# Memory keys and values in the first FFN, and a reordered attention stage, in an eight-core encoder layer

### What is the reference?

```python
def mem_kv(mem, g, wk, wv):                      # 256 memory tokens of the prompt stream
    m = rms_norm(mem, g)
    return m @ wk, m @ wv                        # both are also outputs

def mem_attend(h, k, v, wq, wo):                 # 4 heads of 256
    q = h @ wq
    s = einsum('bthd,bmhd->bhtm', q, k) * (256 ** -0.5)
    o = einsum('bhtm,bmhd->bthd', softmax(s), v)
    return o @ wo

def encoder_layer(x, conv_buf, s0, mk, mv, lb, w):
    x = x + 0.5 * swiglu(rms_norm(x), ...)       # first FFN, 1024 -> 2816 -> 1024
    z = rms_norm(x) @ w_in
    y_conv = conv_group(...)                     # 512 channels, causal width 31
    y_hgrn = hgrn_group(...)                     # gated recurrence, RMSNorm, output gate
    x = x + concatenate([y_conv, y_hgrn]) @ w_out
    x = x + mem_attend(rms_norm(x), mk, mv, wq, wo)
    x = x + 0.5 * swiglu(rms_norm(x), ...)       # second FFN
    return x                                     # then a final RMSNorm
```

### What was edited?

Memory norm, keys and values move from the attention stage into the first FFN's second and third weight group, one step (`MSTEP`) after the up projection of a given unit, in the bank that the FFN's transposes used. GpSimd's queue loads wk and then wv into one buffer, the second after the fourth product. The prompt stream's keys are now transposed from the rows instead of being multiplied a second time; keys and values go to DRAM in bf16 and come back when attention starts. Attention's instruction order is written anew on all engines: output projection of one row group between the softmax tiles of the next, q of the group after next behind them, three shared banks for q, output projection and probabilities times values, two pairs of banks for scores, and the copies of the attention output on VectorE instead of ScalarE. In HGRN the transposes of y stand later in a slot. Some semaphores are merged, with the same meaning.

```diff
+        MSTEP = {(1, 0, 1): ("m", 0), (1, 1, 1): ("m", 1), (1, 1, 3): ("kv", 0), (1, 2, 1): ("kv", 1), (1, 2, 3): ("kt", 0),
+                 (1, 3, 1): ("kv", 2), (1, 3, 3): ("kv", 3), (2, 0, 1): ("kt", 1), (2, 1, 1): ("kv", 4), (2, 1, 3): ("kv", 5),
+                 (2, 2, 1): ("kv", 6), (2, 2, 3): ("kv", 7)}
...
# GpSimd, first FFN, in the loop over weight groups
+                    if gi == 1 and p == 0:
+                        e.dma_start(out=wkv[:], in_=wk_d.rearrange("(k p) f -> p k f", p=128)).then_inc(l_wkv, 16)
+                        rstds("mem", 0, 2)
+
+                        w.wait_ge(s_kv, 4)
+                        e.dma_start(out=wkv[:], in_=wv_d.rearrange("(k p) f -> p k f", p=128)).then_inc(l_wkv, 16)
...
# GpSimd, attention
-            e.dma_start(out=wkv[:], in_=wk_d.rearrange("(k p) f -> p k f", p=128)).then_inc(l_wk, 16)
-            rstds("mem", 0, 2)
+            e.dma_start(out=wq[:], in_=wq_d.rearrange("(k p) f -> p k f", p=128)).then_inc(l_wq, 16)
             rstds("attn", 0, 4)
...
             for i in range(2):
                 if i == 1:
+                    rstds("attn", 4, 8)
+                    e.dma_start(out=wo[:], in_=wo_d.rearrange("(k p) f -> p k f", p=128)).then_inc(l_wo, 16)
+                    rstds("attn", 8, 12)
                     w.wait_ge(s_cT, 2)
                 e.dma_start(out=ktm[:], in_=ck_in[i].rearrange("(t p) d -> p t d", p=128)).then_inc(l_ck, 16)
+                e.dma_start(out=Vt[1 + i][:], in_=cv_in[i].rearrange("(t p) d -> p t d", p=128)).then_inc(l_cv, 16)
+            rstds("attn", 12, NT)
...
# SyncE, attention
             gain("attn", n_xattn)
+            w.wait_ge(t_KT, 16)
+            w.wait_ge(t_kvb, 32)
+            e.dma_start(out=KT[0][:], in_=kt_dram).then_inc(l_KV, 16)
+            e.dma_start(out=Vt[0][:], in_=v_dram).then_inc(l_KV, 16)
...
# TensorE, first FFN, one memory step
+            def memory_step(kind, i):
...
+                    w.wait_ge(l_wkv, 16 if i < 4 else 32)
+                    w.wait_ge(s_xTc, NB["mem"] + 2)
+                    w.wait_ge(s_kvo, i)
+                    w.wait_ge(s_kvb, i)
+                    w.wait_ge(s_KTm, min(2, i // 2))
+                    mt, dh = i % 4 // 2, i % 2
+                    for k in range(KC):
+                        mm = e.matmul(mB, lhsT=mnT[:, k, mt * 128:(mt + 1) * 128], rhs=wkv[:, k, dh * 512:(dh + 1) * 512],
+                                      start=(k == 0), stop=(k == KC - 1))
+                    mm.then_inc(s_kv, 1)
...
# TensorE, HGRN, one slot
                     if two:
                         head("zq", i)
+                        head("zq", i + 1)
+                        rows_proj("g", q + 1)
+                    elif nxt:
+                        rows_proj("v", q + 1)
+                    chunk_state(q, 1)
                     if q >= 1:
                         y_transposes(q - 1)
                     if two:
-                        head("zq", i + 1)
-                    elif nxt:
                         rows_proj("v", q + 1)
...
+                    outs(q)
+                    if q >= 1:
                         out_proj(q - 1, 0)
                         out_proj(q - 1, 1)
...
# TensorE, attention: order of the new pipeline
+                for gi in range(1, 5):
+                    ns = len(segs_of(gi))
+                    for si in range(4):
+                        if si < ns:
+                            scores(gi, si)
+                        o_proj(gi - 1, si)
+                        if 4 * gi + 4 + si < NT:
+                            x_transposes(4 * gi + 4 + si)
+                        if gi <= 2 and si < 2:
+                            key_transposes(gi - 1, si)
+                        if 1 <= si < ns:
+                            p_transposes(gi, si - 1)
+                    if gi < 4:
+                        q_proj(gi + 1, 0)
+                        q_proj(gi + 1, 1)
+                    p_transposes(gi, ns - 1)
+                    if gi < 4:
+                        for c in range(2, 8):
+                            q_proj(gi + 1, c)
+                    for c in range(8):
+                        p_v(gi, c)
+                o_proj(4, 0)
```

More of the change, by code:

```diff
@@ L120, in build_nc @@
                 ))
-                yb = [sb(ph, f"yb{i}_{tag}", [128, D], F32) for i in range(4)]
+                if tag == "f1":
+                    wkv = sb(ph, "wkv", [128, KC, D], BF16)
+                    memt = sb(ph, "memt", [128, D], F32)
+                    kvo = memt
+                    mnT = sb(ph, "mnT", [128, KC, NMEM], BF16)
+                    kvb = sb(ph, "kvb", [128, D], BF16)
+                    KTm = sb(ph, "KTm", [128, KC, NMEM], BF16)
+                    mT = ffn_mem[0][6]
+                    mB = mT[:, :].bitcast(F32)
+                else:
+                    yb = [sb(ph, f"yb{i}", [128, D], F32) for i in range(4)]
         with ExitStack() as mph:
@@ L347, in build_nc, with abank @@
         SEG0 = [0, 4, 8, 12, 16]
+        MSTEP = {(1, 0, 1): ("m", 0), (1, 1, 1): ("m", 1), (1, 1, 3): ("kv", 0), (1, 2, 1): ("kv", 1), (1, 2, 3): ("kt", 0),
+                 (1, 3, 1): ("kv", 2), (1, 3, 3): ("kv", 3), (2, 0, 1): ("kt", 1), (2, 1, 1): ("kv", 4), (2, 1, 3): ("kv", 5),
+                 (2, 2, 1): ("kv", 6), (2, 2, 3): ("kv", 7)}
+        AORD = [("q", c) for c in range(8)]
+        for g_ in range(5):
+            if g_ >= 1:
+                AORD += [("o", 8 * g_ - 8 + i) for i in range(8)]
+            if g_ < 4:
+                AORD += [("q", 8 * g_ + 8 + c) for c in range(8)]
+            AORD += [("pv", 8 * g_ + c) for c in range(8)]
+        AORD += [("o", 32), ("o", 33)]
+        AAT = {use: n for n, use in enumerate(AORD)}
+        ATORD = [("x", t) for t in range(8)] + [("p", i) for i in range(4)]
+        for g_ in range(1, 5):
+            for i_ in range(4):
+                ATORD += [("x", 4 * g_ + 4 + i_)] if 4 * g_ + 4 + i_ < NT else []
+                ATORD += [("k", 2 * g_ - 2 + i_)] if g_ <= 2 and i_ < 2 else []
+                ATORD += [("p", 4 * g_ + i_ - 1)] if 1 <= i_ < (4 if g_ < 4 else 2) else []
+            ATORD += [("p", 4 * g_ + (3 if g_ < 4 else 1))]
+        ATAT = {use: n for n, use in enumerate(ATORD)}
+        def abank(kind, i):
+            return pA[AAT[kind, i] % 3]
         def rows_of(t):
@@ L389, in sp @@
                             in_=x_in[g * 512:(g + 1) * 512, :].rearrange("(t p) d -> p t d", p=128)).then_inc(l_x[g], 16)
-            w.wait_ge(s_pad, 1)
+            w.wait_ge(s_set, 1)
             e.dma_start(out=xres[0:64, 16, :], in_=x_in[2048:2112, :]).then_inc(l_x[4], 16)
+            e.dma_start(out=memt[:], in_=mem_in[0:128, :]).then_inc(l_mem, 16)
+            gain("mem", n_mem)
+            w.wait_ge(s_xn, NB["mem"] + 1)
+            w.wait_ge(s_sq, NB["mem"] + 1)
+            e.dma_start(out=memt[:], in_=mem_in[128:256, :]).then_inc(l_mem, 16)
+            for k, dst in enumerate((mk_out, mv_out)):
+                for mt in range(2):
+                    w.wait_ge(s_kvo, 4 * k + 2 * mt + 2)
+                    e.dma_start(out=dst[mt * 128:(mt + 1) * 128, :], in_=kvo[:]).then_inc(t_kvo, 16)
+                    if k == 1:
+                        w.wait_ge(s_kvb, 4 * k + 2 * mt + 2)
+                        e.dma_start(out=v_dram[:, mt, :], in_=kvb[:]).then_inc(t_kvb, 16)
+                if k == 0:
+                    w.wait_ge(s_KTm, 2)
+                    e.dma_start(out=kt_dram, in_=KTm[:]).then_inc(t_KT, 16)
             after_ffn(w, 0)
@@ L640, in norm_T @@
                 mm.then_inc(s_xT, 1)
+            def memory_step(kind, i):
+                if kind == "m":
+                    norm_T(NB["mem"] + i, mT)
+                elif kind == "kv":
+                    w.wait_ge(l_wkv, 16 if i < 4 else 32)
[8 more added lines that the diff above has]
+                    mm.then_inc(s_kv, 1)
+                else:
+                    w.wait_ge(s_kvo, 2 * i + 2)
+                    w.wait_ge(s_kvb, 2 * i + 2)
+                    for k in range(KC):
+                        mm = e.transpose(out=mT[:, k * 128:(k + 1) * 128], in_=kvb[:, k * 128:(k + 1) * 128], identity=idb[:])
+                    mm.then_inc(s_mkT, 1)
             def ffn(p):
@@ L678, in gate_up @@
                         mm.then_inc(s_pu, 1)
+                        if p == 0 and (gi, ti, fi) in MSTEP:
+                            memory_step(*MSTEP[gi, ti, fi])
                         if gi == 0 and fi >= 1 and 4 * ti + (4, 4, 5, 7)[fi] < NT:
@@ L972, in attn @@
                 nb = NB["attn"]
[L973 to L985, removed]
@@ L1007, in norms, with claim @@
-                def norms(gi):
-                    for t in tiles_of(*AG[gi]):
-                        w.wait_ge(s_KT, 12)
-                        w.wait_ge(s_PnT, SEG0[max(0, gi - 1)])
-                        norm_T(nb + t, apT)
+                def claim(kind, i):
+                    n = AAT[kind, i]
+                    if n >= 3:
```

(190 more changed lines are left out.)

308 lines of the change are left out of this document (87 added, 221 removed).

### Where does the old version spend its time?

How to read it: one execution, slowest core, us unless ns; L and a number is a source line. 1 busy time by engine, 2 the same in 40 slices (tenths; PEclk the granted TensorE clock), 3 DMA queues, 4 the chain that set the end, 5 groups by cost and what they waited for, 6 DMA issues and landing times.

```text
span 1921.4 us, 26876 instructions; the slowest of 8 cores (1908.2 to 1921.4 us)
## 1 busy us (share of the span) xinstructions
PE 1601.6 (83%) x9368; PEld 795.5 (41%) x9368; DVE 838.8 (44%) x1279; ACT 583.9 (30%) x1136; POOL 253.0 (13%) x340
## 2 busy tenths in 40 slices
PE   4999999999948963788885547777669999999996
PEld 2444444444426651344442323433334444434443
DVE  2543345443464542556653013434335344453446
ACT  4411111111135433654553325434353101111123
POOL 3200000000064011222212300000041000000003
PEclk9999999999968986899996768888789999999999
DMA  9531204400041009100004920000081402133013
GB/s 206 119 45 23 34 1 66 66 1 1 9 95 45 26 5 152 33 23 23 4 12 93 161 69 1 1 1 0 1 121 34 67 1 34 17 54 62 1 45 137
DMA packets 67814, 90.68 MB, mean 47 GB/s; under 512 B 4580, under 2 KB 48356, under 8 KB 67677
## 3 DMA queue, kind: packets, MB, share of 16 engines
q0 software_dynamic: 46960, 53.67, 18.7%
q1 hardware_dynamic: 20724, 35.30, 5.9%
HBM read 126.58 MB, written 16.04 MB: 74 GB/s over the span
## 4 chain that ended last, share of the span: by engine, by line
PE 70%; DMA 8%; ACT 7%; DVE 6%; issue 6%; POOL 2%; DVEq 0%; ACTq 0%; POOLq 0%; SPq 0%
PE ps_pd_f L696 16%; PE ps_pg_f L664 16%; PE ps_pu_f L676 16%; PE ps_a_pA L1100 3%; PE ps_a_pA L1023 3%; PE ps_c_pc L781 2%; DMA sb_ktm<-ck_in 2%; PE ps_hb L857 2%; PE ps_hb L847 2%; DMA sb_wu_f<-w1u 2%; DMA sb_win<-w_in 1%; PE ps_hb L924 1%; DVE sb_scr L1494 1%; PE ps_c_pG L740 1%; PE ps_c_pV L745 1%
## 5 line engine op out<-in xcount | busy, mean ns | idle before, releaser
L664 PE MATMUL ps_pg_f<-sb_xnT_f,sb_wg_f 128*128 128x512 bf16 (+1 forms) x1760 | 354.4, 345 | 7.0 <-ACT sb_xnT_f L1131 5.5
L676 PE MATMUL ps_pu_f<-sb_xnT_f,sb_wu_f 128*128 128x512 bf16 (+1 forms) x1760 | 350.0, 342 | 1.4 <-DVE sb_hT_f L1518 1.4
L696 PE MATMUL ps_pd_f<-sb_wd_f,sb_hT_f 128*128 128x512 bf16 (+1 forms) x1496 | 339.7, 379 | 3.6 <-DVE sb_xres L1547 3.2
L1161 ACT ACTIVATE sb_sg_f<-ps_pg_f 128x512 f32<-128x512 f32 (+1 forms) x220 | 114.8, 522 | 747.1 <-PE ps_pg_f L664 741.1
L1518 DVE TENSOR_TENSOR sb_hT_f<-sb_sg_f,ps_pu_f 128x512 bf16<-128x512 f32 (+1 forms) x220 | 130.3, 593 | 466.0 <-PE ps_pu_f L676 450.9
L1547 DVE SCALAR_TENSOR_TENSOR sb_xres<-ps_pd_f,sb_xres 128x512 f32<-128x512 f32 (+1 forms) x408 | 275.5, 689 | 66.3 <-PE ps_pd_f L696 33.7
L664 PEld LDWEIGHTS ps_pg_f<-sb_xnT_f,sb_wg_f 128*128 128x128 bf16 x1760 | 151.2, 98 | 177.2 <-issue 17.0
L676 PEld LDWEIGHTS ps_pu_f<-sb_xnT_f,sb_wu_f 128*128 128x128 bf16 x1760 | 150.9, 98 | 167.5 <-issue 2.9
L696 PEld LDWEIGHTS ps_pd_f<-sb_wd_f,sb_hT_f 128*128 128x128 bf16 (+1 forms) x1496 | 142.5, 98 | 187.8 <-issue 28.7
L1494 DVE SCALAR_TENSOR_TENSOR sb_scr<-sb_xres,sb_rstd,sb_gb 128x1024 bf16<-128x1024 f32 x68 | 100.2, 1482 | 112.6 <-POOL sb_rstd L468 66.7
L1122 ACT ACTIVATE sb_scr<-sb_xres 128x1024 bf16<-128x1024 f32 x85 | 89.8, 1057 | 53.3 <-DVE sb_xres L1547 33.5
(11 more groups left out here) (211 smaller groups left out, 1618.4 us busy)
## 6 DMA issues: line engine op xcount, KB each, us to landing
y_out<-sb_yb_f SPq DMA_DIRECT2D x16, 512.0 KB, 2.7
sb_xres<-x_in SPq DMA_DIRECT2D x3, 2048.0 KB, 21.0
sb_wd_f<-w1d POOLq DMA_DIRECT2D x5, 1024.0 KB, 10.8
sb_wd_f<-w2d POOLq DMA_DIRECT2D x5, 1024.0 KB, 8.9
sb_wg_f<-w1g POOLq DMA_DIRECT2D x4, 1024.0 KB, 13.8
sb_wu_f<-w1u POOLq DMA_DIRECT2D x4, 1024.0 KB, 18.0
xn_dram<-sb_c_xg SPq DMA_DIRECT2D x4, 1024.0 KB, 4.8
sb_hxg<-xn_dram SPq DMA_DIRECT2D x4, 1024.0 KB, 7.1
```

What stands on the lines that cost most here:

```text
L664: mm = e.matmul(pg[b][:, 0:n], lhsT=wgs[s][:, k, fi * 128:(fi + 1) * 128], rhs=xnT[:, k, c0:c0 + n], start=(k == 0), stop=(k == KC - 1))
L676: mm = e.matmul(pu[b][:, 0:n], lhsT=wus[s][:, k, fi * 128:(fi + 1) * 128], rhs=xnT[:, k, c0:c0 + n], start=(k == 0), stop=(k == KC - 1))
L696: mm = e.matmul(pd[d % 3][0:rows, :], lhsT=hT[i % 2][:, fi, lc:lc + rows], rhs=wds[s][:, fi, dh * 512:(dh + 1) * 512], start=(fi == 0), st ...
L1161: e.activation(out=sg[b][:, 0:n], in_=pg[b][:, 0:n], func=AF.Silu).then_inc(s_sg, 1)
```

### How long did it take before?

| | before |
|---|---|
| time, median of 3 runs | 1927.44 us (1922.41 to 1941.52) |
| time of the profiled execution | 1923.0 us |
| its span on the slowest core | 1921.4 us |
| TensorE busy | 1601.6 us, 83% |
| VectorE busy | 838.8 us, 44% |
| ScalarE busy | 583.9 us, 30% |
| GpSimd busy | 253.0 us, 13% |
| DMA queue of GpSimd | 53.67 MB |

### Did it help?

New time over old: 0.9558, so faster.

| | before | after |
|---|---|---|
| ratio of times, after to before | | 0.9558 (95%: 0.9513 to 0.9603) |
| undisturbed executions | 1928.29 us median of 4 | 1842.49 and 1846.49 us |
| time of the profiled execution | 1923.0 us | 1846.49 us |
| its span on the slowest core (core 1 in both) | 1921.4 us | 1844.9 us |
| TensorE busy | 1601.6 us, 83% | 1587.7 us, 86% |

In two more executions of the kernel after (2001.70 and 2111.38 us) the cores of one die had a mean granted clock of 0.78 to 0.84 against 0.94 on the other die; they are not part of the ratio. It means some 85 us less; the two profiled executions differ by 76.5 us, and these are the ones that can be taken apart. The chains of waits of core 1 in both show where each stage begins: at the load of its gain or of its weights.

What follows compares the result with a forecast made beforehand. Attention was taken as bound by loads first, then by handoffs between engines, the first FFN by TensorE; -78 - 35 - 8 + 18 + 21 = -82 us, from 1927 to 1845 us, between 1812 and 1880.

Steps and rivals of the forecast that it cites:

- The head: Attention from HGRN's end to q's first projection: only wq's load remains, some 21 us instead of 99.5, 78 us gone.
- The stall in the first FFN: First FFN, third weight group: weights queued behind wv land late, about 19 us stall plus lower clock, 21 us lost.
- The memory work on TensorE: First FFN: takes in 64 matmuls of 512 columns and some transposes, 18 us added, all on the path.
- slow side: Twelve memory steps stall TensorE some 5 us each, attention's loop wins nothing, weight stall doubles: 1950 us; chance slower 0.03.
- Attention's loop: First q projection to next gain, 256 us: about a third winnable, transpose bank and copies keep part; 35 us gained.
- HGRN: HGRN's slots wait about a microsecond for y; over seventeen slots 8 us allowed as gain.

### Why was the prediction right, and where its sizes were off?

The main cause of the outcome is that attention's head lost the making of the memory keys and values, with their loads and stores: from HGRN's end to the first q projection it took 99.5 us before and 22.5 after, 77.0 us less, where the two profiled executions differ by 76.5 in all. Elsewhere the change gave and took about as much: the first FFN, which took the work in, grew by 35.8 us, attention's loop won 21.7 and HGRN 13.4. So the move itself was worth some 41 us net, and the new orders some 35.

- **The head, 78 us forecast, 77.0 measured: right.** The prediction said that only wq's load would be left there, and it was: 22.2 us of 22.5. It named the load of wk and a late load of cached keys as what went away. That list was too short. With the cached keys loaded ahead of the other weights in the kernel before, the kernel won only 9 us; products, stores and a gain held the first projection at nearly the same place. With fewer squares ahead of the products and the gain ahead of the stores as well, it won 17 us, and the head was still 84.7 us long. So some 17 of the 77 us were a matter of order. Most of the other 60 came from taking the loads of wk and wv, the products and the stores out of the stage; how much of it a second buffer for the stores, or the multiplication for the keys that the change leaves out, would have won inside attention was not tested (in the chain of that run the two stores and that multiplication are some 24 us). The sum stood all the same, because it was read from what must remain (one load) and not from what goes away.
- **The stall in the first FFN, 21 us forecast, 18.5 measured: the mechanism right, with two errors of opposite sign in it.** The steps were that wv is issued after the fourth product, that the next weight group's loads stand behind it in the same queue, and that TensorE needs them earlier: 19 us of waiting and 2 for a lower clock. TensorE waited 11.0 and 2.6 us, as the gate weights landed 26.7 us after the product and the up weights 32.9, where the forecast had both at 37. The next 24 matmuls ran wholly or in part at the lower clock level (3.57, 3.57 and 2.92 us for eight instead of 1.73, together 4.9 us). With wv's load placed behind these weights, and nothing else changed, the waits went, the clock stayed up, and the kernel took 1828.5 us instead of 1842 to 1846.
- **The memory work on TensorE, 18 us forecast: about right.** Eight products of 1.73 us and four groups of transposes of 0.45 us are 15.6 us. The copies and stores behind them, which the prediction named as its slow side at 5 us a step, cost TensorE nothing that its waits show.
- **Attention's loop, 35 us forecast, 21.7 measured (26.4 in the median of the eight cores): the term that was mis-sized.** The prediction saw about a third of 256 us to win from idle time and a low clock, took 35, and left the rest to the single transpose bank and the copies. Those did hold TensorE, for 17.5 us of waits ahead of transposes; 8.4 of them stand ahead of the cached keys' transposes, which the change moved from the head into the loop and which the prediction did not price there. It missed a wait just as large: 18.4 us for the normalised probabilities. VectorE runs its program in order, and the new order puts the normalisation of one tile behind the residual addition, which itself waits for the output projection that TensorE has just done; in one tile of the trace its exponentials had been ready for 11 us. With the normalisation ahead of the residual addition these waits fell to 1.6 us, 5.0 us of waits for the bank's copies came instead, and the loop took 213.2 us in the median of the cores instead of 229.6. Which part of the new order, the banks and the moved copies won the first 21.7 us was not tested.
- **HGRN, 8 us forecast, 13.4 measured: mis-sized on the other side.** The prediction took half a microsecond for each of seventeen slots after seeing one wait of 1.1 us. The waits for y were 18.7 us in total, in twelve slots, and fell to 2.0; 9.0 us of shorter waits for the state came in their place. With the old order put back, the 18.7 us were back, and HGRN took 314.1 us.

The errors in the terms, +13 us in the loop, -5 in HGRN, -3 in the first FFN and +1 in the head, cancelled for the most part. That the forecast of 1845 us lies so near the 1842 and 1846 us measured is in that part luck; that the head gave the 77 us is not.

### What carries over to other kernels?

Size the gain of moving work out of a stage by what must still run there before the next thing can start, not by the longest item in the chain: when that item alone was taken out here, 9 us of its 39 were won, as other work was ready to end nearly as late. When a load for later is put into a queue behind a wait, look at what is issued behind it: a prefetch that waits for a product delays every weight load after it, and here its place alone cost 16 us. In a pipeline of several engines check the in-order engines too: an operation whose inputs are long ready must not stand behind one that waits for the engine which is to be fed. Here putting two VectorE operations in the other order took the kernel from 1842 and 1846 us to 1830.

### What did the hardware show beyond that?

The price of a stall is more than its wait: after waits of 11.0 and 2.6 us TensorE's next 24 matmuls took 4.9 us more than at the upper clock level, before the level rose again. The granted clock was 1.00 in the 105 us before that stretch, 0.81 in its 55 us, and 1.00 in the 40 us behind it.

Cores running the same program in the same execution drifted apart, in part by their loads. In the profiled execution after, the load of w_in that HGRN waits for took 21.1 us on core 4 and 26.8 us on core 1, that of wq 17.0 and 22.2 us: 11 of the 30.6 us between their spans of 1814.3 and 1844.9 us. Before, the spans lay between 1908.2 and 1921.4 us, though the load of w_in took from 23.2 to 29.0 us there too. Why certain cores load faster was not tested.
